# Experts of an MoE layer taken in an order computed on the chip: large and small in turn instead of by number

## The diff under test

Each expert gets a size key, 64 times its number of blocks plus a tie break by its number; the tie break puts experts 0 and 1, which are being loaded already, ahead of all. The keys are ranked on the chip, rank 0 the largest, and rank r gets the turn value min(2r, 67-2r): experts 0 and 1 come first, then the largest, the smallest, the second largest, the second smallest, and so on to the middle ranks. A comparison of the turn values replaces the strict triangle, and a list `perm` of the expert of each turn tells the load queue which weights to load.

```diff
+        ecol, tie, size, less, more, rcol, pcol, qcol, prow   # small tiles, 32 partitions
...
+        perm = r7("expert_of_turn", [1, NE], I32)
...
                 def load(e, odd):
+                    own = sp.value_load(perm[0:1, bass.ds(e, 1)], min_val=0, max_val=NE - 1)
...
-                        load_half(sp, u, e, odd)
+                        load_half(sp, u, own, odd)
+                sp.wait_ge(s_pe, 1)
                 with sp.Fori(2, NE - 1, 2) as e:
...
                     if t == 1:
+                        link(V.tensor_reduce(rcol[:], cbef[0:NE, 0:NE], X, ALU.add))
+                        link(V.tensor_scalar(ecol[:], rcol[:], -1.0, float(NE - 1), ALU.mult, ALU.add))
+                        link(V.tensor_scalar(tie[:], rcol[:], float(NE - 2), float(1 << 17), ALU.is_ge, ALU.mult))
+                        link(V.tensor_tensor(tie[:], tie[:], rcol[:], ALU.add))
...
                 V.tensor_scalar(nbb[:], nbc[:].to_broadcast([NE, P]), 1.0, None, ALU.max).then_inc(s_nb, 1)
+                dve.wait_ge(s_nb, 1)
+                V.scalar_tensor_tensor(size[:], nbb[:, 0:NE], 64.0, tie[:].to_broadcast([NE, NE]),
+                                       ALU.mult, ALU.add).then_inc(s_sz, 1)
                 place(NT)
+                dve.wait_ge(s_sr, 1)
+                size_row, rank_row = bank(5)[0:NE, 0:NE], bank(0)[0:NE, 64:64 + NE]
+                V.tensor_tensor(less[:], size_row, size[:], ALU.is_lt).then_inc(s_ls, 1)
+                link(V.tensor_tensor(more[:], size_row, size[:], ALU.is_gt))
+                link(V.tensor_reduce(rcol[:], more[:], X, ALU.add))
+                link(V.tensor_scalar(qcol[:], rcol[:], -2.0, float(2 * NE + 3), ALU.mult, ALU.add))
+                link(V.scalar_tensor_tensor(pcol[:], rcol[:], 2.0, qcol[:], ALU.mult, ALU.min))
+                dve.wait_ge(s_rr2, 1)
+                link(V.tensor_scalar(prow[:], rank_row, -2.0, float(2 * NE + 3), ALU.mult, ALU.add))
+                link(V.scalar_tensor_tensor(prow[:], rank_row, 2.0, prow[:], ALU.mult, ALU.min))
+                V.tensor_tensor(turn[:], prow[:], pcol[:].to_broadcast([NE, NE]), ALU.is_gt).then_inc(s_tn, 1)
+                V.tensor_tensor(at_turn[:], ramp[0:NE, RB + 2:RB + 2 + NE], pcol[:].to_broadcast([NE, NE]),
+                                ALU.is_equal).then_inc(s_et, 1)
                 dve.wait_ge(s_fe, 1)
...
                 normed(NT)
+                dve.wait_ge(s_pm, 1)
+                V.tensor_copy(perm[:], bank(5)[0:1, 128:128 + NE]).then_inc(s_pe, 1)
...
-                pe.wait_ge(s_nb, 1)
-                strict, incl = cbef[0:NE, 0:NE], ident[0:NE, 0:NE]
+                strict, incl = turn[:], ident[0:NE, 0:NE]
+                pe.wait_ge(s_sz, 1)
+                nc.tensor.matmul(bank(5)[0:NE, 0:NE], size[:], incl, start=True, stop=True).then_inc(s_sr, 1)
+                keep_busy(4)
+                pe.wait_ge(s_ls, 1)
+                nc.tensor.matmul(bank(0)[0:NE, 64:64 + NE], cone[0:NE, 0:NE], less[:], start=True, stop=True) \
+                    .then_inc(s_rr2, 1)
+                keep_busy(2)
+                pe.wait_ge(s_tn, 1)
                 nc.tensor.matmul(bank(1)[:, 0:NE], nbb[:], strict, start=True, stop=True)
...
+                pe.wait_ge(s_et, 1)
+                nc.tensor.matmul(bank(5)[0:1, 128:128 + NE], ecol[:], at_turn[:], start=True, stop=True) \
+                    .then_inc(s_pm, 1)
                 keep_busy(8)
```

More of the change, by code:

```diff
@@ L1505, in build @@
         bsum = rw("block_number", [P, 2, TILES])
+        ecol = rw("expert_column", [NE, 1])
+        tie = rw("size_tie_break", [NE, 1])
+        size = rw("expert_size_key", [NE, NE])
+        less = rw("smaller_size", [NE, NE])
+        more = rw("greater_size", [NE, NE])
+        rcol = rw("size_rank", [NE, 1])
+        pcol = rw("turn_column", [NE, 1])
+        qcol = rw("turn_column_falling", [NE, 1])
+        prow = rw("turn_row", [NE, NE])
+        turn = size
+        at_turn = more
         rh = Region(r1_at + 4 * 8192, r1_at + 5 * 8192)
@@ L1558, in build @@
         s_nb = sem_b("expert_blocks_ready")
+        s_sz = sem_b("size_keys_ready")
+        s_sr = sem_b("size_row_ready")
+        s_ls = sem_b("smaller_sizes_ready")
+        s_rr2 = sem_b("size_ranks_ready")
+        s_tn = sem_b("earlier_turns_ready")
+        s_et = sem_b("expert_turns_ready")
+        s_pm = sem_b("turn_list_in_psum")
+        s_pe = sem_b("turn_list_ready")
         s_fe = sem_b("first_blocks")
```

## What the kernel has to compute

```python
D_MODEL = 1024; N_EXPERT_GROUPS = 4; EXPERTS_PER_GROUP = 8; N_EXPERTS = 32; TOP_K = 2; D_EXPERT = 512
...
# each token: the best of 4 groups, then the best 2 of its 8 experts (expert_ids, gates)
def expert_block(args):
    xb, e = args
    hid = jax.nn.silu(xb @ w_gate[e]) * (xb @ w_up[e])
    return hid @ w_down[e]
...
return jnp.zeros((T, D), hf.dtype).at[stok].add(ys[dest] * sg[:, None].astype(hf.dtype))
```

## Where the time went without the edit

| | us |
|---|---|
| median of 3 runs | 1539.42 (1536.91 to 1539.92) |
| profiled execution | 1538.33, span 1536.4 |
| PE busy | 1454.1 (95%), granted clock 0.973 |
| gate and up products (L2277) | 360.7 |
| down products (L2302) | 179.9 |
| first and last `hidden` product (L2068) | 885.17 and 1481.41, 49 in all |
| chain that ended last, by `expert_raw<-in_w_up_dram` | 10% of the span |

### Profiler output for the unedited kernel

One profiled execution on the slowest core, in us unless ns is written; L12 is line 12 of the kernel. 1 busy time (PEld: TensorE's weight loads), 2 busy tenths in 40 slices (PEclk: granted clock), 3 DMA queues, 4 the chain that ended last, 5 costly groups with the idle time before them and its releaser, 6 DMA issues.

```text
span 1536.4 us, 27562 instructions
## 1 busy us (share of the span) xinstructions
PE 1454.1 (95%) x8863; PEld 1014.6 (66%) x8864; DVE 635.7 (41%) x1096; ACT 581.2 (38%) x872; POOL 263.8 (17%) x399
## 2 busy tenths in 40 slices
PE   7998998999999999998999888889999999999975
PEld 7897898899999889998887633333333333333333
DVE  6335434632434335376566533333332222224327
ACT  5237314701941222263321254434433223335533
POOL 0460073037034001000000111111111111111110
PEclk9999999999999999999999898999999999999988
DMA  6130231122162564374542599999998476668978
GB/s 226 46 94 15 87 91 49 67 77 100 57 212 83 178 132 123 138 232 137 168 149 97 193 415 421 420 421 383 422 420 351 151 299 250 262 238 336 420 298 334
DMA packets 106210, 329.97 MB, mean 215 GB/s; under 512 B 15198, under 2 KB 60552, under 8 KB 81048
## 3 DMA queue, kind: packets, MB, share of 16 engines
q1 hardware_dynamic: 95112, 300.22, 52.3%
q0 software_dynamic: 8720, 20.27, 4.0%
q10 hardware_dynamic: 2304, 8.46, 1.4%
HBM read 294.52 MB, written 43.94 MB: 220 GB/s over the span
## 4 chain that ended last, share of the span: by engine, by line
PE 38%; DMA 11%; DVE 2%; issue 1%; ACT 1%; SPq 0%; ACTq 0%; DVEq 0%; POOLq 0%
PE psum L2277 17%; DMA expert_raw<-in_w_up_dram 10%; PE psum L2302 9%; PE psum L2176 7%; PE psum L2289 2%; PE psum L2262 1%; PE psum L2199 1%; DMA second_rows<-expert_rows 1%; PE psum L2187 0%; DMA expert_raw<-in_w_down_dram 0%; PE psum L2249 0%; DMA block_rows<-moe_input,slot_table 0%; ACT expert_weights L1693 0%; DVE second_rows L2163 0%; DMA expert_rows<-block_out,block_out_rows 0%
## 5 line engine op out<-in xcount | busy, mean ns | idle before, releaser
L2277 PE MATMUL psum<-expert_weights,block_T 128*64 128x512 f32 x1568 | 360.7, 614 | 7.3 <-issue 7.0
L2277 PEld LDWEIGHTS psum<-expert_weights,block_T 128*64 128x64 f32 x1568 | 114.2, 141 | 214.8 <-issue 211.3
L1693 ACT COPY expert_weights<-expert_raw 128x2048 f32 (+1 forms) x96 | 182.4, 1901 | 181.3 <-issue 75.5
L1693 DVE COPY expert_weights<-expert_raw 128x2048 f32 (+1 forms) x96 | 117.7, 1227 | 222.2 <-DMA expert_raw<-in_w_up_dram 88.9
L750 PE MATMUL psum<-w_hi,h_T_hi 128*128 128x256 f32 x704 | 205.2, 292 | 0.5 <-DVE h_T_lo L592 0.4
L750 PE MATMUL psum<-w_lo,h_T_hi 128*128 128x256 f32 x704 | 198.5, 282 | 0.0
L750 PE MATMUL psum<-w_hi,h_T_lo 128*128 128x256 f32 x704 | 198.4, 282 | 0.0
L2302 PE MATMUL psum<-expert_weights,hidden_T 128*64 128x512 f32 x784 | 179.9, 601 | 4.3 <-ACT expert_weights L1693 4.3
L750 PEld LDWEIGHTS psum<-w_hi,h_T_hi 128*128 128x128 f32 x704 | 133.8, 190 | 7.0 <-issue 5.8
L750 PEld LDWEIGHTS psum<-w_lo,h_T_hi 128*128 128x128 f32 x704 | 133.8, 190 | 0.0
L750 PEld LDWEIGHTS psum<-w_hi,h_T_lo 128*128 128x128 f32 x704 | 133.7, 190 | 0.0
(11 more groups left out here) (302 smaller groups left out, 2250.6 us busy)
## 6 DMA issues: line engine op xcount, KB each, us to landing
expert_raw<-in_w_gate_dram SPq DMA_DIRECT2D x64, 1024.0 KB, 14.3
expert_raw<-in_w_up_dram SPq DMA_DIRECT2D x64, 1024.0 KB, 14.9
expert_raw<-in_w_down_dram SPq DMA_DIRECT2D x64, 1024.0 KB, 12.7
w_raw<-in_w_in_dram SPq DMA_DIRECT2D x21, 1024.0 KB, 5.4
gate_logits<-gate_logits_out ACTq DMA_DIRECT2D x16, 516.0 KB, 3.0
gate_logits_even<-gate_logits SPq DMA_DIRECT2D x8, 516.0 KB, 4.2
gate_logits_odd<-gate_logits SPq DMA_DIRECT2D x8, 516.0 KB, 4.8
x_in<-in_x_prompt_dram SPq DMA_DIRECT2D x8, 512.0 KB, 4.9
```

Source lines behind the costliest of these rows:

```text
L1693: copy(wx[:, u], src).then_inc(s_uc[u], 1)
L2277: m = nc.tensor.matmul(psum[at:at + BLK, 0, :], x_, wx[:, 2 * m_ + u, 512 * k:512 * k + 512], start=(u == 0 and k == 0), stop=(u == 1 and ...
```

## Timing with the edit

Run time went down by 1.1%.

| | before | after |
|---|---|---|
| median | 1539.67 us (1536.91 to 1541.95, 4 runs) | 1521.32 us (1521.06 to 1522.14, 4 runs) |
| ratio | | 0.9887, 95% interval 0.9873 to 0.9902 |
| span of the profiled execution | 1536.4 us | 1519.4 us |

The account below looks back on a forecast made before the run. TensorE (11.74 us per block) and the weight stream (15.4 us per expert) were taken to bound in turn. Sum: 1539.4 - 22.5 (opening) + 3 (tail) + 3.5 (working out the order), about 1523 us, 8 in 10 between 1516 and 1532.

Parts of the forecast that it names:

- The opening: First nine experts, one block each in the old order: 26.6 us of stall, about 4 kept, 22 to 23 us gained.
- The pairs of two blocks and one: Third to 25th expert: a pair computes 35.2 us against 30.8 us of loads, so nothing should be awaited.
- The tail: Last experts, seven of one block in a row instead of five: 9 us of stall instead of 6, 3 us lost.
- The chain that works out the order: Before the first gather: about nine VectorE operations and three TensorE round trips, partly hidden by old placing work, 3 to 4 us lost.
- The strongest way to no gain: All seven small tail experts run at 15.4 us (26 us of stall) and the chain costs 6 us: about 1543 us.

## Review

### Why the prediction was right

The main cause: an expert's weights take 15.0 to 16.5 us to load and one block of it takes TensorE 11.73 us, so a run of experts with one block goes at the pace of the loads, and there are buffers for two experts only. Taken by number, the first nine experts had one block each, and the nine steps from block 0 to 9 took 132.2 us. With large and small in turn they take 106.6 us, 25.7 us less. Three runs isolate this. With all the new instructions but the experts in the order of their numbers, the kernel took 1541.1 us, 0.19% more than the kernel before (95% interval 0.08 to 0.30%), so the gain is all in the order. With the large experts first and 18 small ones in a row behind them, it took 1571.7 us, and that row alone stalled 58 us. With the new order read backwards, so that nine small experts open again, it took 1538.7 us, the opening 133.3 us.

Point by point:

- **The forecast time.** 1523 us forecast, 1521.3 us measured, inside 1516 to 1532.
- **The opening was to lose 22 to 23 us of its 26.6 us of stall.** It lost 25.7: the stall fell from 26.7 to 1.0 us. The step was right and a little small: I had kept 4 us for the first loads, but only the first two steps have any (25.04 us instead of 23.5), since the third expert has four blocks, which compute for 47 us while the next loads run.
- **The pairs of two blocks and one were to hide their loads.** They do. The 35 steps from block 9 to 44 take 411.00 us, 411.01 before. The pair computes for 35.2 us against about 31 us of loads. The margin is seen in the stream: the six slices of the page from 1139.6 to 1367.5 us, all of such pairs, run at 376 to 391 GB/s, where the stream moved about 421 when it was the bound.
- **The tail was to stall 9 us instead of 6, 3 us lost.** It stalls 11.2 us instead of 6.1: 5.1 us lost. In proportion this is the term that was sized worst. I gave the buffers credit for more of the seven small experts than they hold: 9 us is 2.4 stalled steps, and three were stalled. Four loads of the last ones stand on the chain that ended last, 10.5, 14.1, 15.5 and 15.5 us.
- **The chain that works out the order was to cost 3 to 4 us.** It costs 2.5 to 2.8 us by itself: from the numbers of blocks to the first block numbers it takes 4.73 us instead of 1.97, and 4.42 us with the old order kept. The loads do not hide it: the first gather waits for it, and the kernel with the old order kept was 2.8 us slower. The first hidden product comes 4.1 us later. Of the rest, 0.3 us was there before the change acts, 0.6 us comes up to the end of the slot table products, where TensorE ran part of the time at its lower clock, and 0.4 us behind them.
- **The strongest way to no gain** was that the tail stalls at every one of its seven small experts, 26 us. Of its last four steps three are stalled (14.8, 15.5 and 15.7 us; the last takes 12.1); the first of the row live on the two experts in the buffers. The mechanism is real where the row is long: 18 small experts in a row stall 58 us.

The sum by the traces: 4.1 us later at the start, 25.7 us less in the opening, 5.1 us more in the tail, 0.6 us less at the end: 17.0 us off the span. The misses of opening (3 us too little gain) and tail (2 us too little loss) nearly cancel, which is luck, and the reason why the sum came out closer than its terms.

### What to carry to other kernels

When work units of uneven size share a fixed-size load each, the order decides: compare one unit's computing time with its load, and look for runs of units that are shorter than their load. A buffer of two loads hides the first few of a run and none behind them, so the small ones have to be spread over the whole phase, opening and tail alike. The total of loads (30 of about 15.4 us, 462 us) against the total of computing (49 blocks, 575 us) says only that it could all be hidden, not that it is. A third buffer, which would carry a longer run, was not tried.

### What the runs showed of the hardware that was not expected

TensorE's clock moves the small products before the first block by several us. The same 36 slot table products took 5.77 us before the change, 4.79 after it, 4.23 with the old order kept and 7.78 with the order reversed, in one trace each. In the window 864 to 870 us the granted clock was 0.59, 0.61, 1.00 and 0.74 in these four, and 0.50, the lower level of 1.2 GHz, in the window 870 to 876 us of the last, where most of its products lie. Ahead of it TensorE was busy for only 2.8 or 2.9 of the 6 us from 846 to 852 us in all four, waiting for VectorE (2.16 us in one piece). The clock fell at different moments: from 852 to 858 us it was 0.77, 0.75, 0.50 and 0.62, though up to there the last three run the same instructions but for one, a subtraction in place of an addition. Where it had fallen to 0.50 already (the old order kept) it was back at 1.00, the level of 2.4 GHz, for the slot table products. With large experts first it went the same way (0.50, then 1.00, and 4.23 us). The Trainium skill, "TensorE: Matmul & The Clock Gate", Part 1, says that "the default state is throttled, and activity releases the throttle", and that the number of slow products at the start of one kernel varies by run. The traces agree with the first: with the old order kept the clock came back after a window of 0.50 in which TensorE was busy for 5.93 of 6 us. They show a like spread in the middle of a kernel, 4.23 to 7.78 us for the same work. Products whose result nobody reads, there to keep TensorE busy, pay too, and hold up what stands behind them. TensorE's timeline of the kernel before, then of the kernel after:

```profile
859.53 2.05 PE L2170 MATMUL psum<-ident 128*128 128x128 f32 x16
862.63 5.77 PE L2249 MATMUL psum<-block_onehot,place_onehot 128*128 128x64 f32 x36 [1.05 <-DVE block_onehot L2056]
```

```profile
863.74 3.78 PE L2214 MATMUL psum<-ident 128*128 128x128 f32 x16
867.32 4.79 PE L2303 MATMUL psum<-block_onehot,place_onehot 128*128 128x64 f32 x36
```

After the change the 16 filler products took 3.78 us instead of 2.05, and the slot table products started 1.6 us after VectorE had their input ready (865.67). A difference of 1 to 3 us in this stretch of one trace is therefore no evidence of an effect of a change.

Waiting for loads lowers the clock as well, and part of that is paid. In 40 us windows of stalled stretches the granted clock was 0.87 (before, from 920 us), 0.88 (order reversed, from 970 us) and 0.94 (after, from 1400 us). The gate and up products behind the last awaited load of the tail took 9.47 us before the change and 8.78 after it, where they take 7.02 in the steps without a wait; with the large experts first they took 7.09, so it does not happen each time.

The last down products start 4.3 us after the last hidden rows are turned even where no weights are awaited (reversed order: 4.26 us of idle put down to "issue"; with the large experts first it is 6.00 us). In all five traces they start 7.55 to 7.59 us after the last `hidden` product does. In the code, the block loop's empty passes for blocks 49 to 63 stand between the two on TensorE. That they are the cause is argued and was not tried.

The load stream held 413 to 422 GB/s in the 40 us windows in which it was the bound. The Trainium skill, "DMA: Bandwidth & Descriptors", section Bandwidth, gives 425 GB/s for 16 MB read by a core alone, and 341 GB/s for 1 MB. The traces agree to 3% with the figure for 16 MB, though these loads are of 1 MB: each took 11 to 15 us from issue to landing (medians of the pages), so several were on their way at a time.
